# Two fused transformer blocks on one core: the end of block 2 is worked in two halves of 128 tokens, with fp32 weights used whole

## The diff under test

- SEC ends with wa. wb, wo and wq are taken out of the list of split tiles: their tiles are loaded whole (`RAW`, 28 tiles in 24 places: ring, the split slots, the high-part region) and multiplied as fp32, by `whole` and the "wb" step, with no high and low parts of weights or tokens.
- wb, wo, the norm and the turning of the tokens are made for tokens 0 to 127 first, then two query tiles for that half, then route of its first head. wb of tokens 128 to 255 and two more query tiles stand before the first pair; wo of the second half, its norm and the other queries are put behind single pairs of gathers (`beside`), the routes likewise (`choice`). The gate's exponential stands behind that pair's ScalarE work.
- Early gather buffers are 5, plus three that wait only for wb's and the merge's last step of the second half; the others come free in the order of their last use.
- The residual is added in PSUM by a matmul with the identity (`turn_y`) instead of by VectorE at the end.
- In attention, mask and row maximum are one VectorE instruction; the division by the row's sum is ScalarE's.

```diff
-    work += [("proj", "wa", j) for j in range(4)] + [("proj", "wb", j) for j in range(4)]
+    work += [("proj", "wa", j) for j in range(4)]
...
+RAW = [("wb", c) for c in range(4)] + [("wo", d) for d in range(8)] + [("wq", j) for j in range(16)]
...
+def beside():
+
+    at = {1: [("query", 4, 0, 128)], 2: [("query", 5, 0, 128)], 11: [("query", 6, 0, 128)], 12: [("query", 7, 0, 128)],
+          13: [("norm", 1)], 14: [("turn_h", 1, 0), ("turn_h", 1, 1)]}
+    at.update({3 + d: [("wo", 1, d)] for d in range(8)})
+    at.update({15 + j: [("query", j, 128, 256)] for j in range(4)})
+    at.update({20 + 2 * j: [("query", 4 + j, 128, 256)] for j in range(4)})
+    at.update({19 + 2 * j: [("query", 8 + j, 0, 256)] for j in range(8)})
+    return at
+def choice():
+
+    at = {}
+    for hd, c in ((1, 0), (2, 5), (3, 13), (4, 22), (5, 28), (6, 34), (7, 40)):
+        at.update({c + p: ("route", 0, hd, p) for p in range(5)})
+    at.update({45 + p: ("route", 1, 0, p) for p in range(5)})
+    at.update({50 + p: ("route", 1, 1, p) for p in range(5)})
+    for hd in range(2, 8):
+        at.update({8 * (hd + 5) + p: ("route", 1, hd, p) for p in range(5)})
+    return at
...
-    out = [("query", 0), ("sub", 0), ("query", 1), ("sub", 1), ("norm",)] + [("turn_h", t, h) for t in range(2) for h in range(2)]
-    out += [("route", 0, 0, 2), ("route", 0, 0, 3)]
-    for hd in range(1, 8):
-        out.append(("queries", hd))
...
+    for c in range(4):
+        out += [("wb", 0, c), ("wb out", 0, c)]
+    out += [("wo", 0, 0, 1), ("wo out", 0, 0), ("wo out", 0, 1)]
+    for d in range(2, 8):
+        out += [("wo", 0, d), ("wo out", 0, d)]
+    out += [("first",), ("query out", 0, 0, 128), ("sub", 0), ("query out", 1, 0, 128), ("sub", 1), ("norm", 0),
+            ("turn_h", 0, 0), ("turn_h", 0, 1), ("route", 0, 0, 2), ("norm out", 0), ("turn_h out", 0, 0), ("turn_h out", 0, 1),
+            ("route", 0, 0, 3), ("exp", 0, 0), ("route", 0, 0, 4)]
+    for c in range(4):
+        out += [("wb", 1, c), ("wb out", 1, c)]
+    for j in (2, 3):
+        out += [("query", j, 0, 128), ("query out", j, 0, 128)]
+    extra, routes = beside(), choice()
...
+    for c in range(128):
+        t, k0 = divmod(2 * c, 128)
+        out += [("gather", t, k0), ("dot", t, k0)]
+        out += extra.get(c, [])
+        if c in routes:
+            out.append(routes[c])
+        if c in (40, 41, 100, 101):
+            out.append(("turn_y", c // 64, c % 2))
+        out.append(("second", t, k0))
...
-        gbuf = [AA[:, 6144:8192], AA[:, 4096:6144], HF[:, 4096:6144], HF[:, 6144:8192], work[:, 0:2048], work[:, 2048:4096]]
-        gbuf += [AA[:, 2048:4096]]
...
+        gbuf = [AB[:, 2048:4096], work[:, 0:2048], work[:, 2048:4096], AA[:, 2048:4096], AA[:, 6144:8192]]
+        NE = len(gbuf)
+        rings = [(both(("ring", 2 * i)), ring[:, 2 * i:2 * i + 2, :].rearrange("p s c -> p (s c)")) for i in range(4)]
+        rings.sort(key=lambda x: x[0][0][0] != "wb")
+        later = rings[:2] + [((("gated", 3),), AA[:, 8840:10888])] + rings[2:]
+        for i in range(4):
+            later.append((both(("WF", 2 * i)), WF[:, 2048 * i:2048 * i + 2048]))
+            later.append((both(("HF", 2 * i)), HF[:, 2048 * i:2048 * i + 2048]))
+        later.append((tuple(("query", j) for j in range(16)), AA[:, 4096:6144]))
...
+            def whole(key, i, rhs, ks, ready):
+                o = (bank(*key) if ks[0] == 0 else bank_of(*key))[:, 0:rhs[0].shape[1]]
+                q.wait_ge(*raw_in(i))
+                w = raw_at(i).rearrange("p (k c) -> p k c", k=8)
+                for k in ks:
+                    q.wait_ge(*ready(k))
+                    x = e.matmul(o, w[:, k, :], rhs[k], start=k == 0, stop=k == 7)
+                if ks[-1] == 7:
+                    x.then_inc(*mm.to(*key))
...
-                    e.scalar_tensor_tensor(out=P_, in0=bank_of("s2", n)[:, 0:w], scalar=rq[:, 4 * i + hd:4 * i + hd + 1],
-                                           in1=sel[:, i, 0:w], op0=ALU.mult, op1=ALU.min).then_inc(*dv.to("ps", "s2", n))
-                    q.wait_ge(*dv.now())
-                    row_max(n, P_, 1.0, "2")
+                    e.tensor_tensor_reduce(P_, bank_of("s2", n)[:, 0:w], sel[:, i, 0:w], rq[:, 4 * i + hd:4 * i + hd + 1], -3e38,
+                                           ALU.add, ALU.max, small[:, c:c + 1]).then_inc(*dv.to("ps", "s2", n))
+                    q.wait_ge(*dv.now())
+                    e.tensor_scalar(small[:, c + 1:c + 2], small[:, c:c + 1], -1.0, None, ALU.mult).then_inc(*dv.to("nm2", n))
...
+            for i, (w, n) in enumerate(RAW):
+                s_ = raw_slot(i)
+                if i < 8:
+                    q.wait_ge(s_lo, NW - NS + i + 1)
+                elif i < 16:
+                    q.wait_ge(*mm.at("w", NW - 4 + (i - 8) // 2))
+                elif i < 24:
+                    q.wait_ge(*mm.at("w", NW - 1))
+                else:
+                    q.wait_ge(*mm.at(RAW[s_][0], 1, RAW[s_][1]))
+                e.dma_start(raw_at(i), T[w][n]).then_inc(s_raw[s_], 16)
```

More of the change, by code:

```diff
@@ new lines, in raw_slot @@
+def raw_slot(i):
+    return i if i < 24 else i - 20
+def beside():
[6 more added lines that the diff above has]
+    return at
@@ new lines, in choice, with peer_order @@
+def choice():
[7 more added lines that the diff above has]
+    return at
+def peer_order(early, later):
+    out = []
+    for c in range(4):
[11 more added lines that the diff above has]
+    extra, routes = beside(), choice()
+    done = {("wb", 1, c): -1 for c in range(4)}
+    done["gated", 3] = -1
+    for c in range(128):
[7 more added lines that the diff above has]
+        out.append(("second", t, k0))
+        for s in extra.get(c, []):
+            done[s[:2] if s[0] == "query" else s] = c
+            out.append((s[0] + " out",) + s[1:])
+        if c in routes and routes[c][3] in (0, 3):
+            out.append(("exp" if routes[c][3] else "sub out",) + routes[c][1:3])
+        if c == 67:
+            out.append(("finish", 0))
+    out.append(("finish", 1))
+    free = [(-1, n) for n in range(early)] + [(max(done[x] for x in keys) + 1, early + i) for i, keys in enumerate(later)]
+    buf, use = {}, {}
@@ L262, in peer_order @@
         use[n] = times + 1, (t, k)
[L264 to L277, removed]
     return out, buf
@@ L296, in program @@
         s_x = [sem("x_in0"), sem("x_in1")]
+        s_raw = [sem(f"whole_weights_in{i}") for i in range(24)]
         s_uk, s_k, s_out, s_aon = sem("wuk_wuv_in"), sem("subkeys_in"), sem("out_stored"), sem("attn_out_gain_in")
@@ L417, in program @@
         ya_p = [(Hs[:, 0, k, 256:512], Hs[:, 1, k, 256:512]) for k in range(4)]
-        yb_p = [(Hs[:, 0, 4 + k, 256:512], Hs[:, 1, 4 + k, 256:512]) for k in range(4)]
-        mgp = AR[:, 0:4096].rearrange("p (h j t) -> p h j t", h=2, j=8)
+        yb_f = AB[:, 0:2048].rearrange("p (h n t) -> p h n t", h=4, n=2)[:, :, 1, :]
+        mg = AA[:, 0:2048].rearrange("p (t k c) -> p t k c", t=2, k=8)
         st = small[:, 32:48]
@@ L425, in program @@
         hN = AA[:, 0:2048].rearrange("p (t d) -> p t d", t=2)
-        yN = AA[:, 2048:4096].rearrange("p (t d) -> p t d", t=2)
         hF = AA[:, 4096:6144].rearrange("p (k t) -> p k t", k=8)
         rt_ = small[:, 32:34]
-        Hq = HR[:, 0:4096].rearrange("p (h k t) -> p h k t", h=2, k=8)
-        HQ = [(Hq[:, 0, k, :], Hq[:, 1, k, :]) for k in range(8)]
-        qp = AB[:, 0:4096].rearrange("p (j t) -> p j t", j=16)
+        sqt = AB[:, 3072:4096].rearrange("p (k c) -> p k c", k=8)
+        qp = AB[:, 0:4096].rearrange("p (t j c) -> p t j c", t=2, j=16)
         idx = AB[:, 4096:4352].bitcast(U32).rearrange("p (a b) -> p a b", a=2)
@@ L435, in program, with pieces @@
         D = AB[:, 4864:5888].rearrange("p (s c) -> p s c", s=8)
[L436 to L458, removed]
-        gbuf = [AA[:, 6144:8192], AA[:, 4096:6144], HF[:, 4096:6144], HF[:, 6144:8192], work[:, 0:2048], work[:, 2048:4096]]
-        gbuf += [AA[:, 2048:4096]]
[L462 to L465, removed]
+        def pieces(region, *shapes):
+            at, res = 0, []
+            for shape, dt in shapes:
+                n = int(np.prod(shape))
+                a = region[:, at:at + n]
+                at += n
+                assert at <= region.shape[1]
+                if dt is not F32:
+                    a = a.bitcast(dt)
+                res.append(a.rearrange("p (a b) -> p a b", a=shape[0]) if len(shape) == 2 else a)
+            return res
+        sub, cand = pieces(kc[:, KC["perm2"][0]:KC["cap"][1]], ((4, 256), F32), ((2, 256), F32))
+        oh, wk3 = pieces(AA[:, 8192:8840], ((512,), F32), ((128,), F32))
+        best, = pieces(AB[:, 5888:6144], ((16, 16), F32))
+        top, topi, topf, bpos, ij, ijf, isel = pieces(
+            AA[:, 10888:11264], ((2, 16), F32), ((2, 16), U32), ((2, 16), F32), ((16,), U32), ((2, 16), U32), ((2, 16), F32),
+            ((2, 16), F32))
         W, TILES = [], {}
@@ L505, in program @@
```

(209 more changed lines are left out.)

140 lines of the change are left out of this document (30 added, 110 removed).

## What the kernel has to compute

```python
def dsa_attention(...):            # 4 heads of 128, 256 tokens, causal, top-64 keys kept
    ...
    att = jnp.where(valid[:, :, None, :], att, jnp.float32(-1e30))
    p = jax.nn.softmax(att, axis=-1).astype(v.dtype)
    return jnp.einsum('bqhn,bqnd->bqhd', p, v_sel)

def second_block(...):
    ...
    g = jax.nn.sigmoid(gates.reshape(bsz, s, N_BRANCHES, d))
    merged = g[:, :, 0, :] * (y_a @ w_a_out[l]) + g[:, :, 1, :] * (y_b @ w_b_out[l])   # wa, wb: 512 x 1024
    h = h + merged @ w_o[l]                                                            # wo: 1024 x 1024
    hn = rms_norm(h, norm2_g[l])
    h = h + peer(hn, peer_wq[l], peer_subkeys[l], peer_u[l], peer_v[l])                # wq: 1024 x 2048

def peer(xn, wq, subkeys, u_tab, v_tab):          # 8 heads, 16 experts each of 16384
    q = (xn @ wq).reshape(bsz, s, PEER_HEADS, 2, PEER_HALF)
    sub = jnp.einsum('bshpd,hpnd->bshpn', q, subkeys, preferred_element_type=jnp.float32)
    s_top, i_top = lax.top_k(sub, PEER_TOPK)
    cand = ...                                    # 16 x 16 sums of the two halves
    best, pos = lax.top_k(cand, PEER_TOPK)
    expert = jnp.take_along_axis(cand_idx, pos, axis=-1)
    gate = jax.nn.softmax(best, axis=-1)
    ...                                           # per block of 128 tokens:
        ub = u_tab[eb]
        vb = v_tab[eb]
        a = jax.nn.gelu(jnp.einsum('td,ted->te', xb, ub, preferred_element_type=jnp.float32))
        return jnp.einsum('te,ted->td', (gb * a).astype(vb.dtype), vb)
```

## Where the time went without the edit

| | us |
|---|---|
| time, median of 3 runs | 1578.32 (1577.64 to 1578.69) |
| profiled execution, its own time | 1575.32 |
| its span in the profile | 1573.3 |
| TensorE busy / VectorE / ScalarE / GpSimd | 1414.1 / 1122.5 / 617.9 / 396.9 |
| gathers (software queue) | 298.08 MB in all with the rest of that queue, 46.9% of 16 DMA engines' span |
| all DMA | 435.95 MB |

### Profiler output for the unedited kernel

How to read it: one execution, slowest core, us unless ns; L and a number is a source line. 1 busy time by engine, 2 the same in 40 slices (tenths; PEclk the granted TensorE clock), 3 DMA queues, 4 the chain that set the end, 5 groups by cost and what they waited for, 6 DMA issues and landing times.

```text
span 1573.3 us, 19644 instructions
## 1 busy us (share of the span) xinstructions
PE 1414.1 (90%) x7213; PEld 1046.4 (67%) x7213; DVE 1122.5 (71%) x2290; ACT 617.9 (39%) x1353; POOL 396.9 (25%) x385
## 2 busy tenths in 40 slices
PE   7899999999999999999999998888888877777777
PEld 5688888889887999999899994333333333333322
DVE  5976775457876687777897778667677666666754
ACT  5222122213555544454565654333333333333322
POOL 0000110001200100011006235454445544444440
PEclk9999999999999999999999999999999999899999
DMA  9754585446642465564445689999999999999996
GB/s 355 258 179 149 173 298 173 162 127 184 211 139 62 123 211 179 175 183 158 161 132 173 199 324 411 421 421 422 421 421 421 422 421 422 421 422 421 422 421 284
DMA packets 86191, 435.95 MB, mean 277 GB/s; under 512 B 9488, under 2 KB 13584, under 8 KB 53072
## 3 DMA queue, kind: packets, MB, share of 16 engines
q0 software_dynamic: 45024, 298.08, 46.9%
q1 hardware_dynamic: 41072, 136.62, 26.8%
HBM read 433.61 MB, written 1.05 MB: 276 GB/s over the span
## 4 chain that ended last, share of the span: by engine, by line
PE 64%; DVE 16%; DMA 13%; ACT 4%; issue 1%; POOL 1%; SPq 0%; ACTq 0%; DVEq 0%; POOLq 0%
PE ps L585 15%; PE ps L587 15%; PE ps L586 15%; PE ps L1003 14%; DMA HF<-in_puv,AB 6%; DMA WF<-in_puv,AB 4%; DMA work<-in_puv,AB 2%; DVE WR L1409 2%; DVE work L2245 2%; DVE HF L2245 1%; ACT L1384 1%; DVE ring L2245 1%; DMA ring<-in_w_ada 1%; ACT WR L1023 1%; PE ps L623 1%
## 5 line engine op out<-in xcount | busy, mean ns | idle before, releaser
L585 PE MATMUL ps<-HR,WR 128*128 128x256 f32 (+2 forms) x1224 | 389.5, 318 | 8.5 <-DVE WR L1409 6.9
L587 PE MATMUL ps<-HR,WR 128*128 128x256 f32 (+2 forms) x1224 | 384.9, 314 | 0.0
L586 PE MATMUL ps<-HR,WR 128*128 128x256 f32 (+2 forms) x1224 | 384.9, 314 | 0.0
L1409 DVE TENSOR_TENSOR WR<-ring,WR 128x1024 fp32r<-128x1024 f32 (+1 forms) x245 | 285.6, 1172 | 119.3 <-ACT WR L1023 119.1
L1023 ACT CAST WR<-ring 128x1024 fp32r<-128x1024 f32 (+1 forms) x245 | 241.9, 993 | 292.6 <-PE ps L587 292.4
L585 PEld LDWEIGHTS ps<-HR,WR 128*128 128x128 f32 x1224 | 234.0, 191 | 26.0 <-issue 7.4
L586 PEld LDWEIGHTS ps<-HR,WR 128*128 128x128 f32 x1224 | 234.0, 191 | 14.2 <-issue 0.2
L587 PEld LDWEIGHTS ps<-HR,WR 128*128 128x128 f32 x1224 | 233.9, 191 | 14.0
L585 PE MATMUL ps<-AR,WR 128*128 128x256 f32 (+1 forms) x535 | 165.5, 309 | 2.4 <-DVE AF L1815 2.4
L586 PE MATMUL ps<-AR,WR 128*128 128x256 f32 (+1 forms) x535 | 165.1, 309 | 0.0
L587 PE MATMUL ps<-AR,WR 128*128 128x256 f32 (+1 forms) x535 | 165.0, 308 | 0.0
(11 more groups left out here) (335 smaller groups left out, 2218.8 us busy)
## 6 DMA issues: line engine op xcount, KB each, us to landing
AB<-in_w_adaT POOLq DMA_DIRECT2D x56, 512.0 KB, 4.5
ring<-in_f1i SPq DMA_DIRECT2D x44, 512.0 KB, 4.3
ring<-in_f2i SPq DMA_DIRECT2D x44, 512.0 KB, 3.6
ring<-in_w SPq DMA_DIRECT2D x29, 512.0 KB, 3.6
ring<-in_f1o SPq DMA_DIRECT2D x21, 512.0 KB, 3.9
ring<-in_f2o SPq DMA_DIRECT2D x16, 512.0 KB, 4.2
ring<-in_wq SPq DMA_DIRECT2D x16, 512.0 KB, 4.6
ring<-in_w_ada SPq DMA_DIRECT2D x12, 512.0 KB, 9.2
```

The source lines that it names most:

```text
L585: e.matmul(o, l[0], r[0], start=first, stop=False)
L586: e.matmul(o, l[0], r[1], start=False, stop=False)
L587: return e.matmul(o, l[1], r[0], start=False, stop=last)
L1409: e.tensor_tensor(WS[:, m % NSP, 1, 0:nk * cols], ring[:, ring_of(m) % NS, 0:nk * cols], WS[:, m % NSP, 0, 0:nk * cols].bitcast(F32), ALU. ...
```

## Expected

The DMA engines, full at about 421 GB/s during the final gathers, were taken as the bound, so the first gather's start and later queue traffic set the end: -16 - 5 + 4 = -17, giving 1561 us, range 1552 to 1571.

## Measured

Change in run time: -1.0%.

The changed kernel takes 1560.45 us (median of 4, 1560.31 to 1562.44) where the kernel before takes 1577.98 us (median of 4, 1576.48 to 1578.69): the ratio is 0.9899, with a 95% interval of 0.9887 to 0.9910. The profiled executions took 1560.31 us (span 1558.5) and 1575.32 us (span 1573.3). The profiled execution of before is faster than all of its timed runs, so the two spans differ by 14.8 us and the medians by 17.5.

The account below looks back on a forecast made before the run.

Parts of the forecast that it names:

- The step: The prediction written before the changed kernel was measured: 1561 us, with chances 0.91 faster, 0.04 within 0.2%, 0.05 slower.
- a run of some 650 us: From the first gather to the last data near 1560.5 us: 649 us at 421 GB/s, carrying 273 MB.
- about 16 us sooner: Start of the first gather, 911.5 us before: sooner because wb, wo and queries ahead cover only the first token half.
- 27.1 us (863.4 to 890.5): From wb's start to the second sub-score matmul: wb 7.5 us, wo 14.7, two queries 3.7, hand-offs some 1.5.
- eight fp32 instructions in 1.13 us: Profile row behind the claim that an fp32 matmul on 128 columns is two instructions of about 0.12 us.
- the 1.5 us charged for hand-offs: Between wb, wo and the queries ahead of the second sub-score matmul: some 1.5 us added for hand-offs.
- perhaps 1.5 us: Ahead of the first gather: VectorE's shorter softmax was to add this much to the gain.
- -5 us for weights: Queues behind the first gather: 2 MB of weights instead of over 4 MB would share them, worth 5 us.
- +4 us for gaps: First 34 pairs of gathers: a 4 us charge for gaps, as buffers absorb nearly all of TensorE's lag.
- the 17 forecast: Whole kernel: predicted gain in us, from -16 - 5 + 4 = -17.
- the buffers would absorb TensorE's new work: First 34 pairs of gathers: eight buffers, growing to 19, each worth 2.5 us, absorb nearly all of TensorE's lag.
- a lag of 35 us: First 34 pairs: about 70 us of second-half TensorE work, at 4.0 us a pair against 4.98 of DMA, puts TensorE behind.

## Afterwards

### Why the prediction was right

**Main cause: the first gather goes sooner, because wb and wo (two weight products, 4 and 8 tiles) of the second half of the tokens no longer stand ahead of it.** The step said that the end is the first gather's time plus a run of some 650 us that the DMA engines fill. It held. The first gather moved from 911.5 to 894.9 us; with wb and wo of the second half put back ahead of it, and all else of the change kept, it went at 916.3 us and the kernel took 1578.91 us, as long as the kernel before (1576.89 beside it); with the first gather alone delayed by 8.5 to 9.7 us (by its start, or counted from the matmul ahead of it) the kernel took 7.6 us more, and its profiled run 10.3. From the first gather to the end of the span it was 661.8 us before, 663.6 after, 659.8 and 665.4 in these two.

The rate of that run is 421 GB/s from 1000 to 1500 us in both kernels. The Trainium skill ("DMA: Bandwidth & Descriptors", section "Where 436 GB/s comes from") gives 435 GB/s as the most that the ports into SBUF can take; the trace agrees, at 97% of it. The same section says that for transfers from HBM the HBM side binds at about 358 GB/s, which it takes as half of what two cores share; the trace doesn't agree for one core running by itself, for 421 GB/s came from HBM here over 500 us.

**The first gather, predicted about 16 us sooner, was 16.6.** Its parts were less exact:

- From wb's start to the second sub-score matmul the step counted 27.1 us (863.4 to 890.5) in place of 41.4; it was 25.7 (862.64 to 888.32). Its terms come to 27.4, not 27.1, and its row of eight fp32 instructions in 1.13 us gives 0.141 us each, not the 0.12 that was taken from it; packed behind one another they took 0.112. So wb took 7.15 us where 7.5 was counted, and the 1.5 us charged for hand-offs didn't appear.
- VectorE's shorter softmax was counted at "perhaps 1.5 us". The stretch that it shortens took 41.2 us before, 38.6 after and 41.2 with the old softmax put back alone: 2.6 us. That run's first gather went at 896.4 us, 1.5 later, although it had come to the stretch 1.05 us earlier. It took 2.1 us more in all, which its spread can't tell from none, so the 2.6 us are shown in the stretch and not in the total.
- The profiled run of after reached that stretch 2.2 us later than the profile of before, by work that the change doesn't touch. The sum is -15.7 (wb to sub-score) - 2.6 + 2.2, and -0.5 that is spread over the rest. That about 16 came out so close is in part luck: both parts were worth more than counted, and this drift took 2.2 us back.

**Two terms failed and in part cancelled: -5 us for weights and +4 us for gaps.** The count of 4 MB of weights behind the first gather came from 649 us at the full 421 GB/s; the DMA engines were not full all that time. In the kernel before, the early stretch shows the loss (the third number from the right is the granted clock, the last the GB/s):

```profile
911.50:915.00 3.50, 3.50 (x31) 3.50 (x31) 3.19 (x14) 1.68 (x3) 2.89 (x3) 1.00 0.48 147
915.00:920.00 5.00, 5.00 (x44) 5.00 (x43) 4.75 (x8) 3.94 (x7) 3.91 (x4) 1.00 0.98 351
...
940.00:960.00 20.00, 17.12 (x101) 13.10 (x101) 18.67 (x55) 8.63 (x24) 11.99 (x10) 1.00 0.95 383
```

Against 421 GB/s that is 2.3 + 0.8 + 1.8, about 5 us lost; and only three weight tiles were issued from 905 us on. The changed kernel has all four of its last tiles there (issues, durations in ns, first and last start):

```profile
L2394 SPq DMA_DIRECT2D ring<-in_wq x4: 327/328/328, 925.6 to 941.9; - x4
```

So the weights brought no 5 us; one tile more, 0.52 MB, costs 1.2 us. The gaps of after, in the first 45 us:

```profile
894.90:897.50 2.60, 2.60 (x26) 2.60 (x25) 2.38 (x11) 0.87 (x3) 1.99 (x3) 1.00 0.40 82
...
905.00:910.00 5.00, 3.09 (x4) 1.51 (x5) 3.04 (x5) 1.63 (x6) 0.47 (x1) 0.57 1.01 428
910.00:915.00 5.00, 5.00 (x21) 2.97 (x20) 4.79 (x21) 1.27 (x5) 1.33 (x1) 0.75 1.00 423
915.00:920.00 5.00, 5.00 (x24) 3.09 (x23) 4.63 (x15) 1.53 (x6) 2.37 (x3) 1.00 0.85 274
```

With the lines between and behind them they come to about 6 us, 1 us more than before. Weights and gaps together make the run behind the first gather some 2 us longer, where the prediction had it 1 us shorter. So the two profiled runs differ by 14.8 us. The medians differ by 17.5, close to the 17 forecast, but the 2.7 us between these two figures stand in no profile and their cause is open: that closeness is luck.

**That the buffers would absorb TensorE's new work held, for a better reason than the one given.** The step took 4.0 us of TensorE for a pair of gathers, from its busy time at a granted clock of 0.91, and a lag of 35 us. With work for it all the time the clock was 1.00, a pair took 3.44 us, a 128-column tile beside it 1.78 and a 256-column tile 3.45: 34 pairs, 20 short tiles and 8 long ones (63 us, where 70 was counted) are 180 us against 34 x 4.98 = 169 us of DMA: by this count, which leaves out the few matmuls of the expert choice, a lag of some 11 us. From 940 to 1240 us the rate was 418 to 423 GB/s in every 20 us, so the lag was absorbed. What the step didn't see is how thin the margin is at the start: with one buffer less, 7 at first, the kernel took 1568.63 us, 8.2 us more, nearly half of the gain. In that run the DMA engines fell to 33 GB/s near 956 us while they waited for TensorE, which had waited for them. The Trainium skill ("Perfetto Trace Analysis", section "Optimization Strategy") says that a gap which repeats on the engine that should be full can mean too few buffers; the trace agrees, with gaps at 910 and 955 us in the run with 7 and none as deep with 8.

**What whole fp32 weights gave:** two instructions of 0.112 us for 128 columns, so 0.45 us for both halves against 0.35 us for the three split matmuls of 256 columns. With wb and wo of both halves ahead of the gather, the first gather came 4.8 us later than in the kernel before, although the shorter softmax was in that run too. Whole weights are not the saving for TensorE. Whether halves with split weights would gain as much was not tried.

### What to carry to other kernels

Where the end is one long transfer-bound run, find what its first transfer needs and move all other work behind it: here 23 us of matmuls that only the second half of the tokens needs. Hidden work is free only while buffers cover the lag, so measure one buffer less. Compare stretches by their length between two marks that both kernels have, not by absolute times, which carry the drift of everything ahead.

### What the runs showed of the hardware

TensorE's granted clock fell in the middle of the run where it had waited for data, and the next pair paid for it. In the run with the first gather delayed alone:

```profile
905.00:910.00 5.00, 0.00 (x0) 0.00 (x0) 1.00 (x1) 0.00 (x0) 3.78 (x5) 0.67 0.93 326
910.00:915.00 5.00, 0.18 (x1) 0.18 (x2) 1.51 (x5) 1.21 (x6) 1.98 (x2) 0.50 0.98 388
915.00:920.00 5.00, 5.00 (x6) 2.00 (x7) 3.65 (x12) 1.68 (x7) 0.00 (x0) 0.50 1.00 424
920.00:925.00 5.00, 5.00 (x24) 3.24 (x23) 4.83 (x16) 1.10 (x6) 0.94 (x1) 0.97 0.98 398
```

With TensorE idle for nearly all of 905 to 914.8 us, the clock comes to 0.50, the lower of its levels (1.2 of 2.4 GHz), and the first pair takes 6.42 us, from 914.82 on; the next takes 3.44. In the changed kernel TensorE is busy 3.09 us of the five from 905 us on, and its first pair takes 6.48 us, in windows at 0.57 and 0.75. That release, 3 us late when there are only 8 buffers, is likely part of its gap at 915 us; how much of it was not tried.
